# A mixture-of-experts trunk on one core: a modulation block moves up behind the output projection, and an expert's weights load without waiting for the gather

## What was changed

The modulation block (16 in layer 0, 22 in layer 1) runs on TensorE right behind the last output projection, ahead of the transposes of tile 1; VectorE adds its bias there. The six transposes back and their stores all stand behind the three router products. SyncE loads both experts of pair 2 ahead of its wait for the stores of `h`; the down weights of pair 2 still wait for the gather.

```diff
@@ matmul_jobs: order of the PSUM banks
         project(layer, 2)
+        modulation(MOD_ROUTING[layer][0])
+        to_features("h2T", layer, 1)
         add(("router", layer, 0), "v")
-        to_features("h2T", layer, 1)
-        back(layer, 0)
         to_features("h2T", layer, 2)
         add(("router", layer, 1), "v")
         add(("router", layer, 2), "v")
-        back(layer, 1)
-        back(layer, 2)
-        modulation(MOD_ROUTING[layer][0])
+        for t in range(NT):
+            back(layer, t)
@@ SyncE, pairs(layer)
                 load(end - 1)
-                slot_free(sp, 1, end)
-                expert_of_third(1)
+                for e in (1, 0):
+                    slot_free(sp, e, end)
+                    expert_of_third(e)
                 sp.wait_ge(h2_out, 48 * (layer + 1))
                 for g, name in enumerate(("moe_w_gate", "moe_w_up")):
                     sp.dma_start(ahead[:, :, g].rearrange("p e c n -> p e (c n)"), weights_of(name, SETS)[:, :, 0:AHEAD * FF])\
                         .then_inc(ahead_in, 16)
                 sp.wait_ge(gathered, 16 * (B + 1))
-                slot_free(sp, 0, end)
-                expert_of_third(0)
                 slot_free(sp, 2, end)
@@ TensorE, project_and_route(layer): the same order as in matmul_jobs
                 project(layer, 2)
+                modulation(MOD_ROUTING[layer][0])
+                normalised(layer, 1)
                 router(layer, 0)
-                normalised(layer, 1)
-                back(layer, 0)
                 normalised(layer, 2)
                 router(layer, 1)
                 router(layer, 2)
-                back(layer, 1)
-                back(layer, 2)
-                modulation(MOD_ROUTING[layer][0])
+                for t in range(NT):
+                    back(layer, t)
@@ VectorE, behind the residual
-                logits(layer, 0)
+                modulation(MOD_ROUTING[layer][0])
                 normalised(2)
                 modulated("h2T", layer, 1)
+                logits(layer, 0)
                 modulated("h2T", layer, 2)
```

## The program it belongs to

```python
mc = split(silu(c_ctx) @ mod_w[l] + mod_b[l], 6)      # context; the same with c for the latents
h  = rms_norm(x, norm2_w) * (1 + scale) + shift
g_prob = softmax(h @ wg + bg);  g_w, g_idx = top_k(g_prob, 1)           # one of 4 groups
e_w, e_idx = top_k(softmax((h @ we + be)[g_idx]), 2);  e_w /= sum(e_w)   # two of its 8 experts
for the two experts e of each token:
    y += g_w * e_w * (silu(h @ w_gate[e]) * (h @ w_up[e])) @ w_down[e]
x = x + gate * y
```

## Baseline

| what | before |
|---|---|
| median of 3 runs (lowest to highest) | 1084.93 us (1084.61 to 1089.51) |
| the profiled execution: its time, its span | 1082.99 us, 1081.2 us |
| busy PE (matmul), DVE, ACT, POOL | 947.9, 432.4, 241.1, 107.0 us |
| moved by DMA | 320.85 MB, mean 297 GB/s |
| chain that ended last | PE 64%, DMA 16%, DVE 9%, SyncE's issues 6% |
| of it, waiting for `moe_w_up` loads | 10.3% |
| SyncE's wait for the gather (L683) | 15.4 us in 2 waits |
| SyncE's wait for the stores of `h` (L696) | 33.2 us in 2 waits |

### Profiler output for the unedited kernel

How to read it: one execution, slowest core, us unless ns; L and a number is a source line. 1 busy time by engine, 2 the same in 40 slices (tenths; PEclk the granted TensorE clock), 3 DMA queues, 4 the chain that set the end, 5 groups by cost and what they waited for, 6 DMA issues and landing times.

```text
span 1081.2 us, 15145 instructions
## 1 busy us (share of the span) xinstructions
PE 947.9 (88%) x6262; PEld 500.2 (46%) x6262; DVE 432.4 (40%) x927; ACT 241.1 (22%) x525; POOL 107.0 (10%) x131
## 2 busy tenths in 40 slices
PE   3799999889996999978897989998997999888885
PEld 2566475467455333333343645666465333333332
DVE  0416675676335232221236223556134333212226
ACT  2144344243022100000003123445031011000002
POOL 0500000110000111111101120000002111111100
PEclk8799999999897999998999899999997999998998
DMA  9945373498747999999997182225957999999992
GB/s 355 293 157 195 117 283 129 154 337 315 326 175 274 390 421 425 424 426 425 424 403 292 56 283 78 83 88 223 382 201 286 403 425 424 425 425 426 425 395 105
DMA packets 86986, 320.85 MB, mean 297 GB/s; under 512 B 10348, under 2 KB 13948, under 8 KB 64129
## 3 DMA queue, kind: packets, MB, share of 16 engines
q1 hardware_dynamic: 71440, 288.86, 67.2%
q0 software_dynamic: 13696, 26.14, 7.3%
q10 hardware_dynamic: 1776, 4.81, 1.1%
HBM read 312.95 MB, written 26.53 MB: 314 GB/s over the span
## 4 chain that ended last, share of the span: by engine, by line
PE 64%; DMA 16%; DVE 9%; SPq 6%; ACT 4%; issue 2%; ACTq 0%; DVEq 0%; POOLq 0%
PE bank L899 28%; PE bank L1234 14%; DMA ARENA<-in_moe_w_up 10%; PE bank L1266 6%; SPq L674 4%; DMA ARENA<-in_moe_w_down 3%; PE bank L939 3%; PE bank L1219 2%; DMA ARENA<-in_mod_w 2%; PE bank L1128 1%; PE bank L1100 1%; PE bank L1067 1%; PE bank L907 1%; DVE X L2074 1%; SPq L677 1%
## 5 line engine op out<-in xcount | busy, mean ns | idle before, releaser
L1234 PE MATMUL bank<-ARENA 128*64 128x512 f32 x936 | 223.9, 634 | 33.2 <-DMA ARENA<-in_moe_w_up 31.6
L899 PE MATMUL bank<-ARENA,hT 128*128 128x512 f32 (+3 forms) x480 | 189.8, 556 | 1.8 <-DVE hT L1787 1.8
L1234 PEld LDWEIGHTS bank<-ARENA 128*64 128x64 f32 x936 | 75.6, 146 | 177.9 <-issue 175.5
L899 PEld LDWEIGHTS bank<-ARENA,hT 128*128 128x128 f32 x480 | 92.8, 196 | 91.2 <-issue 78.0
L1266 PE MATMUL bank<-ARENA 128*64 128x512 f32 x512 | 116.9, 598 | 15.1 <-ACT ARENA L1576 15.1
L2020 DVE TENSOR_TENSOR ARENA<-bank,ARENA 128x256 f32<-128x256 f32 x32 | 13.6, 425 | 239.1 <-ACT ARENA L1566 239.1
L1566 ACT ACTIVATE ARENA<-bank 128x256 f32<-128x256 f32 x32 | 12.3, 384 | 368.6 <-PE bank L1234 347.1
L801 POOL DMA_INDIRECT ARENA<-h_dram,ARENA x32 | 35.6, 1111 | 498.6 <-DVE ARENA L2005 285.1
L2035 DVE SCALAR_TENSOR_TENSOR GATE<-bank,ARENA,GATE 128x512 f32<-128x512 f32 x60 | 42.3, 747 | 81.0 <-PE bank L1266 77.5
L939 PE MATMUL bank<-ARENA,cond 128*32 128x128 f32 x1536 | 54.9, 303 | 17.5 <-DMA ARENA<-in_mod_w 17.5
L899 PE MATMUL bank<-hT,ARENA 128*128 128x384 f32 x192 | 65.0, 501 | 5.4 <-DVE hT L2183 5.4
(11 more groups left out here) (303 smaller groups left out, 983.7 us busy)
## 6 DMA issues: line engine op xcount, KB each, us to landing
ARENA<-in_moe_w_down SPq DMA_DIRECT2D x32, 2048.0 KB, 31.0
ARENA<-in_moe_w_gate SPq DMA_DIRECT2D x26, 2048.0 KB, 30.4
ARENA<-in_moe_w_up SPq DMA_DIRECT2D x26, 2048.0 KB, 34.0
ARENA<-in_mod_w SPq DMA_DIRECT2D x24, 2048.0 KB, 10.7
ARENA<-in_even_w_in SPq DMA_DIRECT2D x6, 2048.0 KB, 8.5
ARENA<-in_moe_w_gate SPq DMA_DIRECT2D x8, 1024.0 KB, 11.2
ARENA<-in_moe_w_up SPq DMA_DIRECT2D x8, 1024.0 KB, 14.1
y_dram<-ARENA POOLq DMA_DIRECT2D x2, 3072.0 KB, 15.4
```

Of the source, the lines that this page charges most:

```text
L899: last = nc.tensor.matmul(out, lhs(c), rhs(c), start=(c == 0), stop=(c == chunks - 1))
L1234: last = nc.tensor.matmul(banks[2 + i % 2][64 * e:64 * e + 64, :], XGT[:, c, 64 * e:64 * e + 64], ahead[:, e, :, c, :] if i == SETS and c ...
```

## Measured

The edit cost 0.62% of the run time.

The changed kernel takes 1092.2 us (median of 20 runs, 1088.93 to 1099.37) against 1084.66 us before (median of 20). The ratio is 1.0062 with a 95% interval of 1.0047 to 1.0078: slower by 5.1 to 8.5 us. The profiled execution after has a span of 1087.1 us, 5.9 us more than that of before.

A forecast was written before the change was run, and what follows sets the result against it. The prediction took the expert pairs to be bound by the DMA stream of weights. Gains of 0.6 and 4.2 us, 4.8 in all, less 0.4 for the gather, gave 1080.5 us, range 1075.5 to 1086.

The forecast's parts named there:

- the gap in the DMA engines ahead of the indices: Before the expert pairs, 335 to 340 us, share 0.38: room for 2 MB, 5.2 us at 401 GB/s, in both layers.
- the order of the compute engines hardly moves the routing: In the routing: VectorE loses about 0.4 us of work; the tile-2 transposes end about 0.9 us later, ScalarE loses copies between.
- the last store of h would go out about 2 us later: In the routing: this store shares engines with the added load, yet lands near 341 us, ahead of the indices at 342.77.
- a gather in more traffic: At the gather behind the routing: 0.4 us taken off the gain because more transfers run beside it.
- the gain of 0.6 and 4.2 us: Pair 3's down weights, layers 0 and 1: about 8.2 us to landing instead of 8.8 and 12.4, 4.8 in all.
- a way to a slower kernel: Late stores of h start gather and first pair 6 us later per layer: 1092 us; slower by over 0.5%, chance 0.07.

## Afterwards

### Why the prediction was wrong

The forecast was 1080.5 us, 4 us faster; the kernel takes 1092.2 us against 1084.66, slower by 0.62% (0.47% to 0.78%).

The main cause: the 2 MB load that no longer waits for the gather runs while the three stores of h run, the stores land late, and the gather, which needs them, goes out late and together with the first loads of pair 3. The first expert product starts 4.8 us later behind the projection in layer 0 (35.4 against 30.7 us) and 2.8 us later in layer 1, 7.6 us in all. With this load put back behind the gather, and the new order kept, the kernel took 1083.8 us, a ratio to the kernel before of 0.9992 (0.9967 to 1.0018), and the product started at 30.5 and 29.0 us. With the loads moved and the old order of the compute engines kept it was 1088.75 us, a ratio of 1.0028 (1.0006 to 1.0050): there the load goes out some 10 us later, behind the last store.

Point by point:

- That the gap in the DMA engines ahead of the indices would be filled was right: their share between 335 and 340 us rose from 0.38 to 0.72, and to 1.00 in the stretch as far behind the projection. But the stretch had not stood free for loads alone: before, the stores of h moved 0.72 MB in it and were done only at its end; after, about 0.7 MB of them was still to come.
- That the order of the compute engines hardly moves the routing was right: the indices came 21.9 us behind the projection in layer 0, against 22.8, and the order alone changed nothing that the timing resolves.
- **The step that failed first** was that the last store of h would go out about 2 us later, share the engines with the added load, and yet "should land near 341 us, still ahead of the indices". Before, this store was issued 12.8 us behind the projection and had landed at 19.8; 341 us is 21.0, with the indices at 22.8. The forecast landing is only 1.2 us later, less than the 2 us given to the issue, so the sharing was put at nothing. Measured, the store was issued at 13.9, 1.0 us later, and landed at 24.4, with the indices at 21.9: the store that the kernel before had waited for 6.9 us took 10.5. The queues of the kernel after between 327.5 and 341 us, from the issue of the first store to the landing of the last (packets, MB, share of the 16 engines), show it, q1 being SyncE's and q10 ScalarE's:

```profile
q1 hardware_dynamic: 396, 2.82, 53.6%
q10 hardware_dynamic: 432, 1.57, 28.6%
```

  With the new order alone, and the load behind the gather, the same stretch took 8.9 us (326.4 to 335.3):

```profile
q10 hardware_dynamic: 432, 1.57, 43.2%
q1 hardware_dynamic: 120, 0.81, 22.0%
```

  The stores are the same 1.57 MB; SyncE's queue moved 2.0 MB less, which is the added load. In the kernel after, no packet of a store moved until 331 us, 3.5 us behind the issue of the first, while SyncE's queue had all of the engines (1.29 MB, 100.4%); with the order alone the first packets moved within 1.6 us of the issue. Why the first ones moved so late is not shown. Between 332 and 335 us both queues moved, 115 packets of SyncE's and 111 of ScalarE's, 0.84 and 0.43 MB. The Trainium skill, "DMA: Bandwidth & Descriptors", section "Queues, rings and completion order", states that each DMA engine takes turns between the queues that have work, a packet at a time. The trace agrees from 332 to 335 us, with nearly as many packets of one queue as of the other.
- **The second** was the term of 0.4 us for "a gather in more traffic". The gather's added time was 3.4 us in layer 0 (7.3 against 4.0) and 1.3 in layer 1. The traffic is that of pair 3's first loads (1.5 MB), which wait for the same stores: before, they went out 4.2 us ahead of the gather in layer 0, after, 0.9 us. With these loads held back until the gather had landed, and all else as changed, the gather took 3.3 and 3.4 us and the kernel 1086.02 us, a ratio of 1.0006 (0.9983 to 1.0029). So the late stores cost more by what they set free at the same moment than by themselves. Nor does it help to have them in time and the load beside the gather: with the 2 MB issued behind the stores and the loads of pair 3, the gather took 9.9 and 8.7 us and the kernel 1090.32 us, a ratio of 1.0044 (1.0018 to 1.0070).
- **The third** was the gain of 0.6 and 4.2 us in the two layers, the time by which the down weights of pair 3 were to land earlier. Against the first product they did lead by 1.4 and 3.9 us, but the next loads wait for TensorE as well (in layer 1 they go out 18.7 us behind the first product before and 18.9 after), and at the up weights of pair 4 the lead was 0 and 1.5 us. From the first product to the end of the pairs the two profiles differ by 0.2 us in all. With the load left out altogether the kernel was 0.5 to 6.4 us faster by the timing, while the pairs in its profile were no shorter; how much a load at no cost would bring is not settled.
- The prediction named a way to a slower kernel: late stores that hold up gather and first pair by 6 us in each layer, less the gain of 4.8, 1092 us. The late stores were the mechanism, but that its sum met the measured time is luck: the delay was 4.8 and 2.8 us, and the gain of 4.8 us to be set against it was not there. The error was to hold it for unlikely: in the kernel before the last store took 6.9 us in layer 0 while only 0.49 MB of loads moved beside it (332.8 to 339.8 us), and 3 us lay between its landing and the indices.

### What to carry to other kernels

A gap in the transfers that stands in front of a small dependent chain (store, gather, first product) was not free room here: the bulk load put there lengthened the wait for the store from 6.9 to 10.5 us, and the gather behind it took 7.3 us and not 4.0. Before filling such a gap, take the slack of the last store and of the gather against what they gate, and ask what else the same semaphore sets free at that moment. In this case a lead of 3.9 us at one load was 1.5 us at the next pair's; so a gain in a stream of loads that wait for buffers is to be followed over several loads, and not read at the first that lands earlier.

### What the runs showed of the hardware that had not been expected

- The first gather moves only 0.17 MB. On quiet engines it took 3.3 us from issue to landing, beside 1.5 MB of loads issued less than 1 us ahead 7.3 us, and beside 3.5 MB 9.9 us (layer 0 in each). Its own queue did not shield this small transfer from bulk loads on another.
- With the loads moved alone, the added load went out 0.6 us behind the last store in layer 0, and that store was waited for 9.6 us, where before it was 6.9. In layer 1 it went out 0.95 us behind, and the store was waited for 4.6 us against 4.7. So a load issued behind a store went with a longer store in one layer and not in the other; what decides it is not shown.
- Three stores issued on ScalarE's queue while SyncE's queue held the engines moved their first packet only 3.7 to 4.1 us behind the first issue; with the new order alone, when less was left on SyncE's queue, it was 1.2 to 1.6 us. Later the two queues moved nearly equal numbers of packets, 115 and 111 in 3 us.
